# The RWKV-7 recurrence of a hybrid layer on eight cores: chunks of 128 tokens with substitution in blocks of 16, or chunks of 64 inverted in 32x32 tiles

## The edit

The recurrence is rewritten; the step stays 128 tokens, but as two chunks of 64, each with its own masked scores, inverse, solve and state update. Decays are no longer centred: the running sum restarts at every 64th token, and the state is kept at a chunk's edge. I - N is inverted from single tokens up, in five doubling levels on diagonal 32x32 tiles: at each level a product with the tile of N, a masked copy on VectorE into `joint`, a product with the inverse so far, a copy on ScalarE, and on VectorE a transpose of 32x32 blocks. A corner product joins two 32-tiles to a full 64x64 inverse. Products are 64x64 (scores, turns to token order, solve, state) or 32x32 (levels, corner). Levels 0 to 2 (low) of step v+2, levels 3 and 4 and the corner (high) of step v+1, and the solve and state (run) of step v take turns, with the operands of step v+3. The substitution, most work of GpSimd, the block masks, and the wide transposes go. The core of the diff (lines left out: what feeds outputs, ScalarE's copies, semaphores, and the removed code, which is shown above):

```diff
-BLOCK = 16
-LEVELS = range(4, 6)
+HALF = 32
+LEVELS = range(5)
+CHUNK = 64
+GROUPS = 2 * PAIRS
...
     class Tensor:
...
+        def products(self, query, v, done):
+            for p, c in both:
+                for e in range(2):
+                    for kind in (B, K):
+                        last = nc.tensor.matmul(front[e][rows_of(e ^ kind), c, p, :], bk[v % 2][rows_of(e), p, c, kind, :],
+                                                query[rows_of(e), p, span(c)], start=True, stop=True)
+                    if p == PAIRS - 1 and c == 1:
+                        last.then_inc(done[e], 1)
...
+            for p, c in both:
+                for e in range(2):
+                    for kind in (B, K):
+                        last = nc.tensor.matmul(front[e][rows_of(e ^ kind), c, p, :], bk[v % 2][rows_of(e), p, c, kind, :],
+                                                keep.ident[rows_of(e), rows_of(e)], start=True, stop=True)
+            last.then_inc(tok_mm, 1)
...
+        def joints(self, v, j, bank, x, done):
+            for p, c in both:
+                for g in range(4):
+                    e, at = g // 2, g % 2 * HALF
+                    here = near[v % 3][e][quarter(g), c, p, at:at + HALF]
+                    rhs = keep.ident[quarter(g), quarter(g)] if x is None else x[quarter(g), c * PAIRS + p, :]
+                    last = nc.tensor.matmul(bank[quarter(g), c * PAIRS + p, :], here, rhs, start=True, stop=True)
+            last.then_inc(done, 1)
+        def inverses(self, j, bank, y, done):
+            for p, c in both:
+                for g in range(4):
+                    i = c * PAIRS + p
+                    last = nc.tensor.matmul(bank[quarter(g), i, :], joint[j][quarter(g), i, :], y[quarter(g), i, :],
+                                            start=True, stop=True)
+            last.then_inc(done, 1)
...
+        def corner(self, v):
+            pe = self.eng
+            pe.wait_ge(high_x_done, 2 * v + 2)
+            pe.wait_ge(full_done, 2 * v + 1)
+            for p, c in both:
+                i = c * PAIRS + p
+                for e in range(2):
+                    top, low = quarter(2 * e), quarter(2 * e + 1)
+                    last = nc.tensor.matmul(high_ps[low, i, :], near[v % 3][e][top, c, p, HALF:CHUNK], turned[4][top, i, :],
+                                            start=True, stop=True)
+            last.then_inc(corner_mm, 1)
+        def full(self, v):
+            pe = self.eng
+            pe.wait_ge(corner_done, v + 1)
+            for p, c in both:
+                i = c * PAIRS + p
+                for e in range(2):
+                    top, low = quarter(2 * e), quarter(2 * e + 1)
+                    nc.tensor.matmul(high_ps[top, i, :], corner[low, i, :], inverse[4][low, i, :], start=True, stop=True)
+                    last = nc.tensor.matmul(high_ps[low, i, :], keep.ident[low, low], inverse[4][low, i, :], start=True, stop=True)
+            last.then_inc(full_mm, 1)
...
+        def from_state(self, v, c):
             pe = self.eng
+            pe.wait_ge(state_in, 2 * v + c + 1)
+            pe.wait_ge(mv_mm, 2 * v + c + 1)
             for p in range(PAIRS):
                 for e in range(2):
+                    rows = rows_of(e)
+                    last = nc.tensor.matmul(sum_ps[rows, 0, p, :], ar[v % 4][rows, p, span(c)], state[rows, NOW, p, :],
                                             start=False, stop=True, skip_group_check=True)
             last.then_inc(p_mm, 1)
...
+        def keys_values(self, v, c):
             pe = self.eng
+            if goes_on(v, c):
+                pe.wait_ge(tok_done, 2 * v + 2)
+                for p in range(PAIRS):
+                    for e in range(2):
+                        rows = rows_of(1 - e)
+                        last = nc.tensor.matmul(end_ps[rows_of(e), 0, p, :], tok[v % 3][e][rows, c, p, :], vals[v % 3][rows, c, p, :],
+                                                start=p == 0, stop=False, skip_group_check=True)
+                last.then_inc(kv_mm, 1)
...
+        def solve(self, v, c):
+            pe = self.eng
+            pe.wait_ge(p_done, 2 * v + c + 1)
+            pe.wait_ge(full_done, 2 * v + 2)
             for p in range(PAIRS):
                 for e in range(2):
+                    rows = rows_of(e)
+                    last = nc.tensor.matmul(solve_ps[rows, 0, p, :], full[v % 2][rows, c, p, :], p1[rows, p, :], start=True, stop=True)
             last.then_inc(u_mm, 1)
+        def ends(self, v, c):
             pe = self.eng
+            q = 2 * v + c
+            pe.wait_ge(u_done, q + 1)
+            if goes_on(v, c):
+                pe.wait_ge(kv_mm, ends_before(v, c) + 1)
                 for p in range(PAIRS):
+                    for e in range(2):
+                        rows = rows_of(e)
+                        last = nc.tensor.matmul(end_ps[rows, 0, p, :], tok[v % 3][e][rows, c, p, :], u[q % 2][rows, p, :],
+                                                start=False, stop=True, skip_group_check=True)
+                last.then_inc(end_mm, 1)
...
     class Vector:
...
         def operands(self, v):
             dve, link = self.eng, self.link
             dve.wait_ge(exp_done, v + 1)
+            dve.wait_ge(th_done, 2 * v + 2)
+            dve.wait_ge(g_done, v + 1)
+            wait(dve, tok_mm, v - 1)
+            before = grown[v % 4][:, :, 0:CHUNK].rearrange("p (u c) t -> p u c t", c=2)
             link(nc.vector.scalar_tensor_tensor(a_e[:], th[:, 1], 1.0, inv[:], ALU.add, ALU.mult))
+            nc.vector.scalar_tensor_tensor(bk[v % 2][:, :, :, B, :], chunks(seg(kk, slice(0, PAIRS), v)), -0.5, chunks(a_e[:]),
+                                           ALU.mult, ALU.mult)
+            link(nc.vector.tensor_tensor(g_e[:], g_e[:], inv[:], ALU.mult))
+            nc.vector.tensor_tensor(bk[v % 2][:, :, :, K, :], chunks(seg(rk, slice(T_K, T_K + PAIRS), v)), chunks(g_e[:]),
+                                    ALU.mult).then_inc(bk_done, 1)
+            wait(dve, p_mm, 2 * (v - 3))
+            nc.vector.tensor_tensor(chunks(ar[v % 4][:]), chunks(seg(kk, slice(0, PAIRS), v)), before, ALU.mult).then_inc(ar_done, 1)
+            if emits(v):
+                upto = grown[v % 4][:, :, 1:CHUNK + 1].rearrange("p (u c) t -> p u c t", c=2)
+                nc.vector.tensor_tensor(chunks(reads[v % 2][:]), chunks(seg(keep.r, slice(0, PAIRS), v)), upto,
+                                        ALU.mult).then_inc(rg_done, 1)
+        def scores(self, v):
             dve = self.eng
+            for e in range(2):
+                dve.wait_ge(score_mm[e], v + 1)
+                wait(dve, corner_mm, v - 2)
+                wait(dve, mv_mm, 2 * (v - 2))
+                nc.vector.copy_predicated(near[v % 3][e][:].rearrange("p c u t -> p (c u) t"), keep.m_strict[:],
+                                          front[e][:].rearrange("p c u t -> p (c u) t")).then_inc(masked[e], 1)
...
+        def low_q(self, v, j):
+            dve = self.eng
+            dve.wait_ge(low_q_mm, 3 * v + j + 1)
+            nc.vector.copy_predicated(joint[j][:], keep.m_level[j][:], low_ps[:]).then_inc(low_q_done, 1)
+        def low_x(self, v, j):
+            dve = self.eng
+            dve.wait_ge(low_q_done, 3 * v + 1) if j == 0 else dve.wait_ge(low_y_done, 2 * v + j)
+            if j == 2:
+                wait(dve, high_q_mm, 2 * v - 1)
+            src = joint[0] if j == 0 else inverse[j]
+            nc.vector.transpose(flat(turned[j][:]), flat(src[:])).then_inc(low_x_done, 1)
...
+        def ends(self, v, c):
             dve, link = self.eng, self.link
+            if not goes_on(v, c):
+                return
+            dve.wait_ge(end_mm, ends_before(v, c) + 1)
+            if emits(v):
+                dve.wait_ge(y_mm, 2 * (v - EMIT) + c + 1)
+            total = grown[v % 4][:].rearrange("p (u c) t -> p u c t", c=2)[:, :, c, CHUNK:CHUNK + 1]
+            link(nc.vector.tensor_tensor(grow[:], state[:, NOW], end_ps[:, 0], ALU.add))
+            link(nc.vector.tensor_tensor(state[:, NOW], grow[:], total.broadcast_to([P, PAIRS, CHUNK]), ALU.mult))
+            if c == 0:
+                dve.sem_inc(state_in, 1)
     class Pool:
...
+        def key_gates(self, v):
             pool = self.eng
+            pool.wait_ge(th_done, 2 * v + 2)
+            wait(pool, bk_done, v)
+            for p in range(PAIRS):
+                last = nc.gpsimd.tensor_scalar(g_e[:, p, :], th[:, 1, p, :], keep.half_ka[:, p, :], keep.rest_ka[:, p, :],
+                                               ALU.mult, ALU.add)
+            last.then_inc(g_done, 1)
...
+        def stages(v):
+            return [0 <= v + n < STEPS for n in (3, 2, 1, 0)]
         @block_of_engines.tensor
         def _(pe):
             t = Tensor(pe)
+            for v in range(-3, STEPS):
+                make, low, high, run = stages(v)
+                if run:
+                    t.from_state(v, 0)
+                if low:
```

(315 more changed lines are left out.)

530 lines of the change are left out of this document (146 added, 384 removed).

## The program it belongs to

```python
def wkv_scan(state0, r, decay, k, v, kk, a, reverse, emit):
    def step(S, inp):
        r_t, w_t, k_t, v_t, kk_t, a_t = inp
        s_kk = jnp.einsum('bhvk,bhk->bhv', S, kk_t)
        S = S * w_t[:, :, None, :] - s_kk[..., None] * (kk_t * a_t)[:, :, None, :] + v_t[..., None] * k_t[:, :, None, :]
        y = jnp.einsum('bhvk,bhk->bhv', S, r_t) if emit else None
        return S, y
    S, ys = lax.scan(step, state0, xs, reverse=reverse)

def rwkv_direction(d, r, k, v, kk, wd, ad, p, state0, emit):
    logw = -jax.nn.softplus(-(p['w0'][d] + jnp.tanh(wd) @ p['w_up'][d]).astype(f32)) - 0.5
    decay = jnp.exp(-jnp.exp(logw)).reshape(shp)
    a = jax.nn.sigmoid((p['a0'][d] + ad @ p['a_up'][d]).astype(f32)).reshape(shp)
    k_d = k * (1 + (a - 1) * p['k_a'].astype(f32).reshape(RWKV_HEADS, RWKV_HEAD))
    S, y = wkv_scan(state0, r, decay, k_d, v, kk, a, reverse=(d == 1), emit=emit)
...
```

## Where the time went without the edit

| | us |
|---|---|
| kernel, median of 2 runs (1020.58 to 1024.9) | 1022.74 |
| profiled execution: its own time / its span, slowest core | 1017.96 / 1016.2 |
| spans of the 8 cores | 1004.2 to 1016.2 |
| recurrence, first operation to last copy of its outputs | 279 to 769 |
| three successive steps begin (z<-state,decay, L966) | 396.76, 430.30, 462.61 |

### Its profile

The page is one execution under the profiler, slowest core; times in us unless marked ns, Lnnn a source line. Parts: engine busy times, 40 slices in busy tenths (PEclk is TensorE's granted clock), DMA queues, the critical chain, the costliest instruction groups (busy, mean ns, idle before and its releaser), DMA issues. The chain is left out here.

```text
span 1016.2 us, 14183 instructions; the slowest of 8 cores (1004.2 to 1016.2 us)
## 1 busy us (share of the span) xinstructions
PE 867.9 (85%) x5508; PEld 687.3 (68%) x5508; DVE 585.4 (58%) x1295; ACT 313.1 (31%) x585; POOL 307.5 (30%) x305
## 2 busy tenths in 40 slices
PE   6958999999876598779777877797989898998996
PEld 1347878888735587778767876787875444768953
DVE  1484367210158879999999999998602701342222
ACT  3442121110022243345334433452433222441001
POOL 5033111111065454456345634565202030000000
PEclk9979999999997788899888988898986999999999
DMA  9901101102251000000000003000004785303950
GB/s 272 312 21 42 42 21 42 30 34 88 94 166 63 1 1 1 2 1 2 1 1 1 1 2 104 2 1 2 2 1 135 222 283 154 136 1 113 325 204 21
DMA packets 16871, 74.78 MB, mean 74 GB/s; under 512 B 1826, under 2 KB 2082, under 8 KB 14500
## 3 DMA queue, kind: packets, MB, share of 16 engines
q1 hardware_dynamic: 16372, 71.90, 21.8%
q10 hardware_dynamic: 432, 1.97, 0.5%
HBM read 71.37 MB, written 2.49 MB: 73 GB/s over the span
## 5 line engine op out<-in xcount | busy, mean ns | idle before, releaser
L725 PE MATMUL turned_ps<-xt,wp 128*128 128x128 f32 x208 | 45.1, 404 | 65.3 <-DVE wp L950 65.3
L940 DVE TENSOR_TENSOR row<-row,block 128x8 f32<-128x8 f32 (+14 forms) x195 | 89.4, 459 | 6.7
L380 PE MATMUL in_ps<-h_hi,in_hi 128*128 128x512 f32 (+1 forms) x312 | 80.5, 367 | 9.0 <-ACT h_hi L504 9.0
L725 PEld LDWEIGHTS turned_ps<-xt,wp 128*128 128x128 f32 x208 | 41.8, 307 | 67.1 <-DVE wp L950 66.9
L457 POOL TENSOR_TENSOR in_lo<-in_raw,in_hi 128x1024 fp32r<-128x1024 f32 x13 | 32.0, 2464 | 175.9 <-ACT in_hi L477 175.9
L380 PE MATMUL in_ps<-h_lo,in_hi 128*128 128x512 f32 (+1 forms) x312 | 79.4, 363 | 3.1 <-DVE h_lo L413 1.4
L380 PE MATMUL in_ps<-h_hi,in_lo 128*128 128x512 f32 (+1 forms) x312 | 78.9, 362 | 0.0
L942 DVE TENSOR_TENSOR x_block<-x_block,row 128x8 f32<-128x8 f32 (+14 forms) x195 | 72.5, 372 | 6.7
L380 PEld LDWEIGHTS in_ps<-h_hi,in_hi 128*128 128x128 f32 x312 | 53.1, 192 | 19.6 <-ACT h_hi L504 10.3
L1013 POOL TENSOR_TENSOR x1t<-x_block,block_mask 128x512 f32<-128x512 f32 x26 | 37.7, 1470 | 91.1 <-DVEq L945 91.1
L802 ACT ACTIVATE th<-front_ps,half_bias 128x128 f32<-128x128 f32 x104 | 28.3, 383 | 119.2 <-PE front_ps L658 119.2
(11 more groups left out here) (286 smaller groups left out, 1848.2 us busy)
## 6 DMA issues: line engine op xcount, KB each, us to landing
rk<-w_in_dram SPq DMA_DIRECT2D x22, 512.0 KB, 6.0
wm<-wm_dram SPq DMA_DIRECT2D x8, 1024.0 KB, 20.5
in_raw<-w_in_dram SPq DMA_DIRECT2D x16, 512.0 KB, 3.8
rk<-w_merge_dram SPq DMA_DIRECT2D x3, 2048.0 KB, 9.8
gate_raw<-w_merge_dram SPq DMA_DIRECT2D x3, 2048.0 KB, 12.9
br_w<-w_merge_dram SPq DMA_DIRECT2D x6, 1024.0 KB, 15.3
x_in<-x_dram SPq DMA_DIRECT2D x10, 512.0 KB, 23.0
po_w<-w_out_dram SPq DMA_DIRECT2D x1, 4096.0 KB, 15.8
```

The lines of the kernel that those rows point to most:

```text
L380: last = nc.tensor.matmul(out_ps[:, b, a:e], w[:, b, k * P:(k + 1) * P], h[:, k, a:e], start=k == 0 and w is w_hi and h is hi, stop=k == K ...
L725: last = nc.tensor.matmul(turned_ps[s][:, p, :], wp[:, p, :], xt_now[:, p, :], start=True, stop=True)
L940: link(nc.vector.tensor_tensor(row[:, :, j + 1:], row[:, :, j + 1:], block[:, :, j:j + 1].broadcast_to([P, HEADS, BLOCK - 1 - j]), ALU.mult))
```

## Timing with the edit

New time over old: 0.9547, so faster.

| | us |
|---|---|
| before, median | 1019.5 |
| after, median (lowest of 11 runs 969.96) | 973.4 |
| ratio, 95% interval | 0.9547, 0.9521 to 0.9573 |
| after, profiled execution: its own time / its span, slowest core | 969.87 / 968.1 |

Faster by 46 us; 970 us was forecast. The profile after: busy time of the engines and their tenths in 40 slices of 24.2 us, the granted clock, and the queue that brings instructions (packets, MB, share).

The account below looks back on a forecast made before the run. TensorE was to bound the new kernel: about 28 us of work plus some 3 us of waits, 31 us a step, 2 us less than before. 13 x 2 + about 25 = 50 us saved gave 970 us, range 880 to 1,085 us.

Parts of the forecast that it names:

- VectorE sets the pace and is relieved: In the recurrence, VectorE's substitution, 16 us a step, paces the old kernel; its replacement takes an estimated 15 us a step.
- TensorE binds next, with 1,008 records a step: In each recurrence step, TensorE becomes the limit, its records rising from some 236 to 1,008 (504 calls).
- Price of the records: half overlap of the tiles makes 28 us of work a step: TensorE's work per step: 49 us if tiles run one after another, about 28 us if row groups overlap by half.
- Some 3 us a step of waits between engines: In each recurrence step, engine waits add some 3 us to TensorE's 28 us, making 31 us, 2 us less than before.
- 13 steps shorter by 2 us each, and about 25 us from the last two steps and the start: Saving over the recurrence: 13 x 2 us plus about 25 us, less one extra filling step included, in all 50 us.
- The strongest other side: the tiles do not overlap at all, 49 us a step, 1,230 us: On TensorE, every record costs 36 or 71 ns, 13 steps take 49 us each, kernel about 1,230 us; chance of slower 0.28.

## Looking back

### Why the prediction was right, and which of its terms were not

The main cause of the measured outcome, 1019.5 to 973.4 us: the row-by-row substitution on VectorE, some 42 small dependent operations a step, set the pace of the old recurrence, and it is gone; but the new form gives about half of that back, because its small products make so many TensorE instructions that their supply, in transfers of 16 KB some 3.9 us apart, sets a new pace. With the substitution alone taken out of the old kernel (a part of the result left out) it took 936.3 us against 1030.8 us on the same chip, ratio 0.908, and a step fell from 32.4 to 25.1 us. The whole rewrite reaches 0.955 and 30.4 us a step. That the supply is the new limit is shown by changing only the number of products: 720, 1,008 and 1,296 pairs of weight load and product a step took 22.7, 30.4 and 38.1 us. A pair here is one weight load and one product as the trace records them; a float32 product is two pairs. That it is the supply, and not another cost of each instruction, is shown by TensorE's idle stretches: from 330 to 700 us 75 of 77 gaps over 0.35 us end 1.1 to 1.7 us after a 16 KB transfer on the instruction queue has landed.

- *VectorE sets the pace and is relieved.* Right. It was foreseen at 15 us a step after the change and measured 63.81 us in 150, which is 12.9 us of a 30.4 us step; before it was 139.75 in 150. What the substitution alone had cost, 95 us, stood in no term of the forecast.
- *TensorE binds next, with 1,008 records a step.* Right in the place and the count, and it is why the gain is 46 us and not 95. Wrong in the way: the sum took the work of the products as the limit, and TensorE is busy only 109.02 of 150 us.
- *Price of the records: half overlap of the tiles makes 28 us of work a step.* Wrong in size. TensorE is busy 109.02 us in 150, which is 22 us a step: 64 records of 32x32 in turns over four row groups (the four quarters of the 128 partitions) pass in 0.6 us, 10 ns each, not the 18 to 22 ns implied. With the same products issued one row group after the other the kernel took 97 us more, so the overlap is real and comes from the order of the calls.
- *Some 3 us a step of waits between engines.* This is the step that failed. TensorE idles 150 - 109 = 41 us in 150, 8.3 us a step, and hardly any of it for another engine: the gaps come about every 127 weight loads, in the middle of groups. The forecast had no term for the arrival of instructions. The two errors cancel by luck: 28 + 3 was said, 22 + 8 was measured, and the step of 31 us was met by 30.4 us.
- *13 steps shorter by 2 us each, and about 25 us from the last two steps and the start.* Measured 24 us in the steps, and 23 us at the end less 5 us at the start, 18 us; another 6 us came behind the recurrence, for which the forecast had no term.
- *The strongest other side: the tiles do not overlap at all, 49 us a step, 1,230 us.* With the overlap of the 32x32 tiles taken away a step took 37.0 us, and the kernel 1081 us where the kernel before took 1031: slower, as that branch said, but by 50 us, not by 200.

The Trainium skill, page "TensorE: Matmul & The Clock Gate", section "Part 3: Packing small matmuls — row/col tiling", says that weight loads overlap running products only where the row group differs. The two orders of the same calls, 15 and 39 ns of busy time a record, are in line with it, though part of the difference may be the clock (0.80 and 0.65).

The same skill, page "Runtime: NRT & Kernel Launch", section "Instruction fetch mechanics", has instructions arrive in blocks of 16 KiB, 256 instructions, fetched ahead, with the cost of a block's edge mostly hidden. The block agrees: with half of the level products left out, 3,456 fewer pairs, 27 fewer transfers came (97 against 124), 256 instructions for each. The hiding does not hold here, where a block is used up in some 2.9 us (109.02 of 150 us busy, over 38 blocks) and the next comes 3.9 us after the last; the measurement decides. In the old kernel, with 236 records in 35 us, products showed no gap of this kind.

Left open: why the next transfer does not start sooner. A transfer lasts 0.9 to 1.5 us, and from 330 to 700 us none began less than 2.3 us after the one before had landed, 2.7 us in the median; the 3.9 us are these two together. With half and with double level products the least was 2.3 us as well, and the old kernel, which needs a block only every 17.6 us, never came near it. How much the clock (0.80 after, 0.89 before, over 450 to 600 us) adds to the step is not measured by itself, but there is little room for it: with half, all and double level products pairs passed at the same 30 to 31 ns at clocks of 0.91, 0.80 and 0.71.

### What to carry to other kernels

Price a TensorE rewrite by instructions as well as by work: in these runs a long stream of float32 products of 32x32 and 64x64 passed at about 30 ns per pair of weight load and product, while a short burst of 32x32 pairs passed at 10 ns each, and each float32 product is two pairs. Once the supply is the limit, each further small product costs that time although TensorE has idle time for it; let small products take turns over row groups. And before replacing a phase, time the kernel with the suspected operations left out: it gives what relieving that engine alone is worth, here 95 us, of which the rewrite, with its own costs, reached half.

### What the runs showed of the hardware that was not expected

- Instructions came to TensorE in 16 KB transfers some 3.9 us apart, and that held with half and with double level products (25 in 100 us in both). TensorE idled some 0.4 to 2.4 us at most edges, until 1.1 to 1.7 us after the landing.
- 32x32 products in turns over four row groups: 64 records in 0.6 us. One row group at a time: 39 to 40 ns of busy time a record, at a granted clock of 0.65.
- Taking away TensorE's waits for VectorE raised its granted clock from 0.89 to 1.00 in the steady steps, and with that a record took 106 ns in place of 116 ns, on top of the waits themselves. Where TensorE idled at block edges, the mean clock was 0.71 with doubled level products, 0.80 as rewritten and 0.91 with half of them; it moved between 1.2 and 2.4 GHz.
- A full TensorE did not always have the full clock: busy 147.25 of 150 us with 32x32 products one row group after the other it was granted 0.65, busy 146.35 of 150 us with the old kernel's larger products 1.00.
